# The last four experts of a gather stage one at a time, with the last two rows fetched in halves

## The edit

Three things. (1) `parts` is 62 pairs and then four single experts, 124 to 127. (2) The rows of experts 126 and 127 are fetched as halves from a view of the table with rows of 4 KB (indices 2e and 2e + 1): both u halves first, then both v halves, each of the latter with its own semaphore. (3) On VectorE a part's gate product stands ahead of the last dot of the next part, and on ScalarE its diagonals ahead of the next part's GELU. At the end, each output half has its own semaphore from TensorE; VectorE scales both halves and adds x to the second, GpSimd adds x to the first half and stores it, SyncE stores the second.

```diff
--- before.py
+++ after.py
@@ -128,6 +128,8 @@
         gate16 = sb("gate16", [P, NJ])
         act16 = sb("act16", [P, NJ])
         idx = sb("idx", [P, NJ], U32)
+        half_idx = sb("half_idx", [P, 2, 2], U32)
+        half_rows = uv_tab.rearrange("n (x d) -> (n x) d", x=2)
         diag = [sb(f"diag{i}", [P, P]) for i in range(4)]
         NARENA = (nc.sbuf_bytes_remaining - LATER) // 4
         NARENA -= NARENA % 8
@@ -1516,11 +1518,18 @@
         diag_done = sem("diag_done")
         y_mm = sem("y_mm")
         y_step = sem("y_step")
+        y_last = sem("y_last")
+        y_done = sem("y_done")
+        y_scaled = sem("y_scaled")
+        late_v = [sem(f"late_v{i}") for i in range(2)]
         out_out = [sem(f"out_out{i}") for i in range(2)]
 
 
         PART = 2
-        parts = [range(j, j + PART) for j in range(0, NJ, PART)]
+        SINGLES = 4
+        SPLIT = 2
+        parts = [range(j, j + PART) for j in range(0, NJ - SINGLES, PART)]
+        parts += [range(j, j + 1) for j in range(NJ - SINGLES, NJ)]
         PARTS_H = HEAD_J // PART
 
         def row_ready(eng, j):
@@ -1540,9 +1549,26 @@
                 if j >= RING:
 
                     pool.wait_ge(y_mm, j - RING + 1)
-                pool.indirect_dma_start(
-                    out=ring[j % RING], out_offset=None, in_=uv_tab[:, :],
-                    in_offset=bass.IndirectOffsetOnAxis(ap=idx[:, j:j + 1], axis=0)).then_inc(row_in[j % RING], 16)
+                row = bass.IndirectOffsetOnAxis(ap=idx[:, j:j + 1], axis=0)
+                if j < NJ - SPLIT:
+                    pool.indirect_dma_start(out=ring[j % RING], out_offset=None, in_=uv_tab[:, :], in_offset=row
+                                            ).then_inc(row_in[j % RING], 16)
+                else:
+                    row = bass.IndirectOffsetOnAxis(ap=half_idx[:, 0, j - NJ + SPLIT:j - NJ + SPLIT + 1], axis=0)
+                    pool.indirect_dma_start(out=ring[j % RING][:, 0:D], out_offset=None, in_=half_rows, in_offset=row
+                                            ).then_inc(row_in[j % RING], 16)
+            for n in range(SPLIT):
+                row = bass.IndirectOffsetOnAxis(ap=half_idx[:, 1, n:n + 1], axis=0)
+                pool.indirect_dma_start(out=ring[(NJ - SPLIT + n) % RING][:, D:2 * D], out_offset=None, in_=half_rows,
+                                        in_offset=row).then_inc(late_v[n], 16)
+
+        def finish_pool(pool):
+            o = slice(0, HALF)
+            pool.wait_ge(y_scaled, 1)
+            pool.tensor_tensor(junk[0][:, o], y_dve[:, o], x_own[:, o], ALU.add).then_inc(y_step, 1)
+            pool.wait_ge(y_step, 1)
+            pool.dma_start(out[:, o], junk[0][:, o]).then_inc(out_out[0], 16)
+            pool.wait_ge(out_out[0], 16)
 
 
 
@@ -1599,10 +1625,15 @@
             for j in range(NJ):
                 pe.wait_ge(diag_done, j + 1)
                 uv = row_ready(pe, j)
+                if j >= NJ - SPLIT:
+                    pe.wait_ge(late_v[j - NJ + SPLIT], 16)
                 for hf in range(2):
                     ins = pe.matmul(bank(hf), diag[j % 4][:, :], uv[:, D + hf * HALF:D + (hf + 1) * HALF],
                                     start=(j == 0), stop=(j == NJ - 1))
-                ins.then_inc(y_mm, 1)
+                    if j == NJ - 1:
+                        ins.then_inc(y_last, 1)
+                if j < NJ - 1:
+                    ins.then_inc(y_mm, 1)
 
         def experts_act(act):
             for x in range(2):
@@ -1634,11 +1665,11 @@
             for i, js in enumerate(parts):
                 if i % PARTS_H == 0 and i // PARTS_H + 1 < PEER_HEADS:
                     gate_exp(i // PARTS_H + 1)
+                if i:
+                    diagonals(i - 1)
                 o = slice(js[0], js[-1] + 1)
                 act.wait_ge(dot_done, js[-1] + 1)
                 act.activation(gel[:, o], dots[:, o], ACT.Gelu).then_inc(gelu_done, 1)
-                if i:
-                    diagonals(i - 1)
             diagonals(len(parts) - 1)
 
         def experts_dve(dve, step):
@@ -1674,6 +1705,11 @@
                 step(dve.tensor_reduce(picked[:, :, :], eq, AX.X, ALU.add))
                 step(dve.scalar_tensor_tensor(out=expert[:, :], in0=picked[:, 0, :], scalar=float(NKEYS),
                                               in1=picked[:, 1, :], op0=ALU.mult, op1=ALU.add))
+                if h == PEER_HEADS - 1:
+
+                    for m in range(2):
+                        step(dve.tensor_scalar(half_idx[:, m, :], expert[:, PEER_TOPK - SPLIT:], 2.0, float(m), ALU.mult,
+                                               ALU.add))
                 dve.tensor_copy(idx[:, h * PEER_TOPK:(h + 1) * PEER_TOPK], expert[:, :]).then_inc(idx_done, 1)
                 dve.tensor_scalar(ce[:, h * PEER_TOPK:(h + 1) * PEER_TOPK], cs[:, :], cs[:, 0:1], None, ALU.subtract
                                   ).then_inc(c_dif, 1)
@@ -1695,14 +1731,15 @@
             gate(0)
             for i, js in enumerate(parts):
                 for j in js:
+                    if i and j == js[-1]:
+
+                        weigh(i - 1)
                     uv = row_ready(dve, j)
                     if j >= 2:
                         dve.wait_ge(dot_done, j - 1)
                     dve.tensor_tensor_reduce(out=junk[j % 2], in0=uv[:, 0:D], in1=h2, scale=1.0, scalar=0.0,
                                              op0=ALU.mult, op1=ALU.add, accum_out=dots[:, j:j + 1]
                                              ).then_inc(dot_done, 1)
-                if i:
-                    weigh(i - 1)
                 h, at = divmod(i, PARTS_H)
                 if at == PARTS_H // 2 and h + 2 < PEER_HEADS:
                     search(h + 2)
@@ -1711,11 +1748,12 @@
             weigh(len(parts) - 1)
 
             dve.wait_ge(dot_done, NJ)
-            dve.wait_ge(y_mm, NJ)
             for hf in range(2):
                 o = slice(hf * HALF, (hf + 1) * HALF)
-                step(dve.tensor_tensor(y_dve[:, o], bank(hf), rows[:, ROW_G2, o], ALU.mult))
-                dve.tensor_tensor(junk[0][:, o], y_dve[:, o], x_own[:, o], ALU.add).then_inc(y_step, 1)
+                dve.wait_ge(y_last, hf + 1)
+                dve.tensor_tensor(y_dve[:, o], bank(hf), rows[:, ROW_G2, o], ALU.mult).then_inc(y_scaled, 1)
+            dve.wait_ge(y_scaled, 2)
+            dve.tensor_tensor(junk[0][:, o], y_dve[:, o], x_own[:, o], ALU.add).then_inc(y_done, 1)
 
 
         block = ctx.enter_context(nc.Block())
@@ -1934,10 +1972,9 @@
             load_weights(seg0["query"] + 1)
             for n in range(seg0["query"] + 2, NSEG):
                 load_weights(n)
-            for hf in range(2):
-                o = slice(hf * HALF, (hf + 1) * HALF)
-                sp.wait_ge(y_step, hf + 1)
-                sp.dma_start(out[:, o], junk[0][:, o]).then_inc(out_out[hf], 16)
+            o = slice(HALF, D)
+            sp.wait_ge(y_done, 1)
+            sp.dma_start(out[:, o], junk[0][:, o]).then_inc(out_out[1], 16)
             for hf in range(2):
                 sp.wait_ge(out_out[hf], 16)
 
@@ -1980,6 +2017,7 @@
             gate2_pool(pool, step)
             delta_pool(pool)
             gather_pool(pool)
+            finish_pool(pool)
 
 
 _INS = ["x", "live", "c_col", "w_ada", "b_col", "b_rows", "w_in", "q_gain_col", "k_gain", "w_uv", "conv_col",
```

## The computation

```python
def peer(h, w_query, sub_keys, u_tab, v_tab):      # h: 1024 tokens x 1024
    def one_block(hb):                             # 128 tokens
        q = (hb @ w_query).reshape(128, 8, 2, 128)
        s = jnp.einsum('thpd,hpnd->thpn', q, sub_keys)
        s_half, i_half = lax.top_k(s, 16)
        cand = s_half[..., 0, :, None] + s_half[..., 1, None, :]
        cand_s, cand_i = lax.top_k(cand.reshape(128, 8, 256), 16)
        i1 = jnp.take_along_axis(i_half[..., 0, :], cand_i // 16, axis=-1)
        i2 = jnp.take_along_axis(i_half[..., 1, :], cand_i % 16, axis=-1)
        expert = i1 * 128 + i2                     # 8 heads x 16 experts per token
        gate = jax.nn.softmax(cand_s, axis=-1)
        act = jax.nn.gelu(jnp.einsum('tpkd,td->tpk', u_tab[expert], hb), approximate=False) * gate
        return jnp.einsum('tpk,tpkd->td', act, v_tab[expert])
    ...
x = x + g2[:, None, :] * peer(...)                 # the output
```

## The kernel as it stood

| what | value |
|---|---|
| time, median of 3 runs | 940.61 us (937.96 to 989.47) |
| the profiled execution, its own time | 939.95 us |
| its span, slowest core | 937.8 us (cores 929.3 to 937.8) |
| mean granted TensorE clock of the cores | 0.908 to 0.922 |
| PE, DVE, ACT, POOL busy | 79%, 60%, 28%, 35% |
| chain that ended last | PE 47%, DMA 29%, DVE 15% |
| DMA of gathered rows in that chain | 25% of the span |
| indirect DMAs of rows | 128, median 23.4 us from issue to landing |
| the two stores of the output | 2.1 us from issue to landing |

### Its profile

The page is one execution under the profiler, slowest core; times in us unless marked ns, Lnnn a source line. Parts: engine busy times, 40 slices in busy tenths (PEclk is TensorE's granted clock), DMA queues, the critical chain, the costliest instruction groups (busy, mean ns, idle before and its releaser), DMA issues.

```text
span 937.8 us, 9330 instructions; the slowest of 8 cores (929.3 to 937.8 us)
## 1 busy us (share of the span) xinstructions
PE 739.6 (79%) x3152; PEld 463.7 (49%) x3152; DVE 564.8 (60%) x1176; ACT 264.1 (28%) x613; POOL 330.1 (35%) x375
## 2 busy tenths in 40 slices
PE   0589889999989999799999778567666667576765
PEld 0566734545478999797757733222222222232222
DVE  1743839977366988974417395554647474744442
ACT  4512324335424444214423212121212111121110
POOL 6027447640153765620000433333232334144310
PEclk9869999999968999969999978989797988799898
DMA  8953770130040343225046999999999999999992
GB/s 250 308 114 113 187 239 22 29 129 1 21 158 1 91 123 100 84 74 148 14 135 185 313 338 332 339 333 335 334 336 335 335 334 335 334 337 328 338 339 75
DMA packets 52720, 194.06 MB, mean 207 GB/s; under 512 B 8897, under 2 KB 11201, under 8 KB 36161
## 3 DMA queue, kind: packets, MB, share of 16 engines
q0 software_dynamic: 19584, 138.42, 44.2%
q1 hardware_dynamic: 33090, 55.05, 19.8%
HBM read 192.93 MB, written 0.52 MB: 206 GB/s over the span
## 4 chain that ended last, share of the span: by engine, by line
PE 47%; DMA 29%; DVE 15%; issue 4%; ACT 3%; SPq 1%; another core or an unknown queue 0%; POOL 0%; POOLq 0%; DVEq 0%; ACTq 0%
DMA arena<-uv_tab,idx 25%; PE pair L1837 14%; PE pair L1603 9%; PE pair L1134 4%; PE pair L1155 4%; PE pair L1559 3%; DMA arena<-w_ada 3%; PE pair L1449 1%; DVE arena L1701 1%; DVE rows L604 1%; DMA arena<-w_in 1%; DVE arena L743 1%; DVE top L742 1%; PE pair L1402 1%; SPq L1909 1%
## 5 line engine op out<-in xcount | busy, mean ns | idle before, releaser
L1603 PE MATMUL pair<-arena,diag 128*128 128x512 f32 x512 | 269.4, 681 | 127.2 <-ACT diag L1630 127.2
L1543 POOL DMA_INDIRECT arena<-uv_tab,idx x128 | 137.7, 1076 | 344.3 <-PE pair L1603 223.8
L1701 DVE CUSTOM_DVE_ANT_0 arena<-arena 128x1024 f32<-128x1024 f32 x128 | 155.3, 1223 | 163.6 <-DMA arena<-uv_tab,idx 163.5
L1603 PEld LDWEIGHTS pair<-arena,diag 128*128 128x128 f32 x512 | 107.3, 217 | 288.6 <-ACT diag L1630 170.2
L1837 PE MATMUL pair<-arena 128*128 128x512 f32 (+3 forms) x560 | 177.4, 477 | 7.5 <-DMA arena<-w_in 6.2
L1837 PEld LDWEIGHTS pair<-arena 128*128 128x128 f32 x560 | 90.8, 193 | 87.3 <-issue 78.4
L1072 POOL TENSOR_TENSOR arena<-arena,level 128x512 f32<-128x512 f32 x56 | 79.5, 1441 | 122.8 <-PE pair L1134 56.4
L1639 ACT ACTIVATE gel<-dots 128x2 f32<-128x2 f32 x64 | 13.0, 203 | 313.5 <-DVE dots L1701 313.5
L621 POOL TENSOR_SCALAR arena<-arena,c_sb 128x128 f32<-128x128 f32 x64 | 45.6, 712 | 50.0 <-DMA arena<-w_ada 44.5
L1134 PE MATMUL pair<-arena 128*128 128x64 f32 x384 | 53.1, 294 | 9.4 <-DVE arena L902 5.0
L1134 PEld LDWEIGHTS pair<-arena 128*128 128x128 f32 x384 | 51.3, 212 | 11.6 <-DVE arena L906 5.0
(11 more groups left out here) (266 smaller groups left out, 877.0 us busy)
## 6 DMA issues: line engine op xcount, KB each, us to landing
arena<-w_ada SPq DMA_DIRECT2D x10, 2048.0 KB, 10.5
arena<-w_in SPq DMA_DIRECT2D x6, 2048.0 KB, 10.0
arena<-w_query SPq DMA_DIRECT2D x4, 2048.0 KB, 10.5
arena<-x SPq DMA_DIRECT2D x2, 2048.0 KB, 14.0
arena<-w_ada POOLq DMA_DIRECT2D x8, 512.0 KB, 5.0
arena<-w_out SPq DMA_DIRECT2D x2, 2048.0 KB, 9.8
arena<-uv_tab,idx POOLq DMA_INDIRECT x128, 23.4
arena<-w_in SPq DMA_DIRECT2D x1, 1024.0 KB, 11.2
```

Of the source, the lines that this page charges most:

```text
L1543: pool.indirect_dma_start(out=ring[j % RING], out_offset=None, in_=uv_tab[:, :], in_offset=bass.IndirectOffsetOnAxis(ap=idx[:, j:j + 1], a ...
L1603: ins = pe.matmul(bank(hf), diag[j % 4][:, :], uv[:, D + hf * HALF:D + (hf + 1) * HALF], start=(j == 0), stop=(j == NJ - 1))
L1701: dve.tensor_tensor_reduce(out=junk[j % 2], in0=uv[:, 0:D], in1=h2, scale=1.0, scalar=0.0, op0=ALU.mult, op1=ALU.add, accum_out=dots[:, j: ...
```

## On the chip

The edit saved 0.55% of the run time.

The changed kernel takes 935.79 us (median of 5 runs) for 941.63 us, ratio 0.9945 with a 95% interval of 0.9925 to 0.9966: about 5.2 us less (0.0055 x 941.63; 3.2 to 7.1 by the interval). The forecast was 8.9 us less.

What follows compares the result with a forecast made beforehand. The prediction took row transfers to bound the last stage. It summed 8.2 us from the product block plus 1.2 from the end, less 0.5 for 4 KB pieces: 8.9 off 940.6, giving 931.7 us, range 926 to 938.

Steps and rivals of the forecast that it cites:

- What bounds the stage: Last stage, 128 expert gathers: transfer of the rows bounds it, DMA engines busy 0.99 of the time at 334 GB/s.
- slots freed some 3 us sooner: Gather ring: moving the gate product ahead of a dot frees slots, but the queue is full, so nothing before the tail.
- The product block: After the last landing: last block of four experts, 8.83 us, shrinks as products start earlier; some 8.2 us removed.
- The way after: From the last landing near 921.7 us to the end of expert 127's product at about 924.2, one product taking 1.85.
- all dots and gates done before the last landing: Experts 126 and 127: first-table halves come ahead of both second halves, so both dots and gates finish before the last landing.
- the 1.8 us that the prediction let run ahead of the landing: Tail: a dot (1.23 us) and its gate steps, done before the last landing because first-table halves arrive first.
- the pieces of 4 KB: Half-row gathers of experts 126 and 127: smaller pieces may cost 0.5 us in transfer.
- the end: After the last product, 5.4 us before: first half's multiply overlaps the last matmul, fewer vector steps follow; 1.2 us off.
- two branches side by side: At the end: VectorE's two steps (1.4 us) and a 2.1 us store; GpSimd's addition 1.44, issue 1.08, then its store.
- a store branch of GpSimd that ends 3 us late: End of the kernel: part of the strongest slower case, giving about 944 us; no separate chance given.

## Afterwards

### Why the prediction was right in its direction and too large in its size

**The main cause.** The change makes the kernel 5.2 us faster (ratio 0.9945) because of what stands behind the last landing of a gathered row. From there to the first scaling of the output 9.7 us passed before and 1.8 us pass now (means of eight cores), while the new end takes 2.7 us more from the first scaling to the end of the span, 7.95 for 5.3. 7.9 - 2.7 = 5.2. The forecast was 8.9 us less, 931.7 us. The measured 935.8 lies inside the stated 926 to 938 because that range was wide, not because each step held: one term had the wrong sign and another was too large.

**What bounds the stage: right.** The prediction said that the gathers run at the pace of the transfers, and that slots freed some 3 us sooner give nothing. The DMA engines are busy 0.99 of the time at 334 GB/s before and 333 after. With the new order alone, which frees the slots sooner, the last dot started 407.05 us behind the first gather, for 407.2 before. The pace is shared by two cores: on core 4 of the changed kernel the transfers ran at 329 GB/s from 895 to 911 us while core 5 ran at 317, and at 412 GB/s from 914 to 920, when core 5 had finished (4 GB/s). The other pairs show the same from 910 to 915 us: cores 0, 2 and 7 at 416 to 425 GB/s, cores 1, 3 and 6 at 6 or less, while core 4, with core 5 still at 212, stood at 342. The Trainium skill, "HBM Reference", section "Specifications (TRN2)", has the two cores of a pair share one HBM domain, and this trace agrees: 412 beside 329 GB/s.

**The product block: right in kind, taken from a slow instance.** The prediction counted a last block of four experts as 8.83 us and let one product remain, 8.2 us saved up to the last product. The 8.83 us came from the slowest core, whose block ran partly at the lower clock (granted clock 0.50, the 1.2 GHz level, from 925.40 to 928.30; its matmuls stood 0.85 us apart there and 0.43 at full clock, 2.4 GHz). The block of core 3, and then that of core 2, all at full clock:

```profile
925.40:928.30 2.90, 2.90 (x4) 1.01 (x3) 0.00 (x0) 0.00 (x0) 0.00 (x0) 0.50 0.00 0
928.80:932.40 3.60, 3.60 (x9) 1.33 (x7) 0.00 (x0) 0.00 (x0) 0.00 (x0) 1.00 0.00 0
```

```profile
923.87:931.00 7.13, 7.12 (x16) 2.96 (x16) 0.00 (x0) 0.83 (x3) 0.00 (x0) 1.00 0.00 0
```

On five of the eight cores the block took 7.13 us, so the mean way from landing to scaling was 9.7 us and not 10.8: the term is 1.1 us smaller. The way after, forecast as about 2.5 us from the last landing to the end of the last product, was 1.8 us to the scaling and some 0.8 us more for the second bank: the size is as forecast. The path is as forecast on four cores only. There TensorE started 126 some 1.3 to 1.8 us ahead of the last landing and ran 127 behind it. The prediction had all dots and gates done before the last landing; on the other four, the slowest among them, the last diagonal was ready at the landing or up to 0.3 us after it, and on the slowest core three products, 5.42 us, ran in one block behind the gate of 125. That the size agrees there too is partly luck.

**Which part gave what.** The gate products and diagonals put earlier, with nothing else changed, took the way from landing to scaling from 9.7 to 6.7 us. With the last four experts taken singly and the scaling that waits for one bank alone it came to 3.4 (that scaling is 0.7 of it: put on the kernel before, the new end took 9.7 to 9.0). The halves took it from 3.4 to 1.8, since the dot and its gate steps run while the v halves land. The 1.6 us agrees with the 1.8 us that the prediction let run ahead of the landing. That the pieces of 4 KB would cost 0.5 us in transfer was not seen, and isn't excluded: where SyncE stored both halves of the output the last landing came 405.9 us behind the first gather with row halves in it, for 406.7 with whole rows and GpSimd's store on the same chip; on another chip it came at 403.2 with row halves and 401.7 with whole rows.

**The step that failed: the end.** The prediction took 1.2 us off the end: about 4.2 us from the end of the last product to the end of the span, for 5.4 before. It took 7.2, so the end became 1.8 us longer. The prediction had priced two branches side by side: two vector steps (1.4 us) and SyncE's store (2.1), and GpSimd's addition (1.44), issue (1.08) and store, also 2.1. GpSimd's own steps were not dearer than that (addition 1.27, issue 0.62 us, landing 2.7 us after the issue starts). Three other things were missed. VectorE's two steps took 1.8 us, as its addition ran 1.07 us beside GpSimd's for 0.69 alone. SyncE's store landed 2.8 us after its issue beside GpSimd's, for 2.1. Above all, the span doesn't end when the stores land: it ended 2.5 us after the last landing where GpSimd stored and waited, 1.2 us after it where GpSimd stored and only SyncE waited, and 0.5 us after it where SyncE stored both halves. These are 0.4, 0.7 and 2.0 us (2.5 for 0.5), which make up the 3.0 us between 4.2 and 7.2 to within 0.1. The prediction did name a store branch of GpSimd that ends 3 us late, but as a rival outside its sum, without a mechanism.

With GpSimd adding and SyncE storing both halves, the end from the last product was 4.5 us, 0.9 us shorter than the old one. So splitting the additions did bring close to the 1.2 us, and GpSimd's store cost 2.7 us on top. With SyncE storing both halves and nothing else altered, the changed kernel took 0.9903 of the time before instead of 0.9945. The new end put on the kernel before, with nothing else changed, lengthened the way from landing to end from 15.0 to 16.8 us (its time, ratio 1.0013, interval 0.9992 to 1.0033, can't tell by itself).

**The sum, put right.** 8.9 forecast, less 3.0 for the end, less 1.1 for the block, and 0.5 back for the transfer cost that wasn't seen: 5.3 us, for 5.2 measured.

**What stays open.** What fills the 1.4 us that go with GpSimd's wait, and the 0.7 us by which the span outlasts the landing without that wait by more than with SyncE's stores, is not in the trace, and no run separates the causes. Nor does a run tell whether the stores land 0.7 us later because GpSimd started one or because they start 0.3 us apart instead of 0.6. The time with SyncE's stores (0.9903) is 1.3 us better than its trace accounts for, within its interval of 3 us. The profiled execution of the changed kernel has the first gathers spread from 505.5 to 519.2 us over the cores, and from 508.5 to 515.2 before; the work ahead of them is the same in both, so I take it as scatter, and this isn't tested. The same holds for the 2.8 us by which the last rows landed sooner in the changed kernel: kernels with the same gathers differed by 1.6 us on one chip, and no run ties the rest to the change. The halves give 1.6 us behind the landing; how much of the whole time that is stays loose, between 0.2 and 2.4 us in pairs of traces and about 2.1 us in the mean spans of all cores over many executions. In those mean spans the new end put on the kernel before costs 0.4 us (standard error 0.6), where its trace has 1.8.

### What to carry to other kernels

In a stage that is bound by transfers, look first at what stands behind the last landing; slots freed sooner gave nothing here, while 9.7 us of dots, gates and products became 1.8 by taking the last items singly and fetching first the half that is needed first. Price such a block as a mean over all cores, not on the slowest one alone, where it may have run at the low clock (8.83 us for 7.13 here). Don't take the landing of the last store for the end of the kernel: read the end of the span against it before moving a store to another engine (0.5 us with SyncE, 2.5 us with GpSimd storing and waiting).

### What the hardware showed that I had not expected

- A span that goes on 2.5 us after all stores have landed when GpSimd started one of them and waits for it, 1.2 us without its wait, 0.5 us without its store.
- Two stores of 256 KB, one by GpSimd and one by SyncE, issued within 0.3 us, landed 2.7 and 2.8 us after their issues; two by SyncE, 0.6 us apart, after 2.1 us each. The Trainium skill, "DMA: Bandwidth & Descriptors", section "Specifications", gives about 1 us to the first byte for a DMA that GpSimd starts and about 0.6 us for one of SyncE. No run here shows that difference: the two stores of the pair took the same time within 0.1 us, and they overlap.
- An addition of 128x512 on VectorE took 1.07 us where it overlapped one on GpSimd, 0.69 us where it ran alone, on all eight cores.
- The transfers of a core rose from 329 to 412 GB/s once its partner had finished.
